# A two-layer decoder with its layers written out: parameters packed into one load, normalised rows transposed before g and b, transposes and modulation placed elsewhere

**Profiler page.** How to read it: one execution, slowest core, us unless ns; L and a number is a source line. 1 busy time by engine, 2 the same in 40 slices (tenths; PEclk the granted TensorE clock), 3 DMA queues, 4 the chain that set the end, 5 groups by cost and what they waited for, 6 DMA issues and landing times.

```text
span 1732.4 us, 24646 instructions
## 1 busy us (share of the span) xinstructions
PE 1646.2 (95%) x8854; PEld 910.4 (53%) x8920; DVE 660.9 (38%) x1242; ACT 432.4 (25%) x907; POOL 47.3 (3%) x53
## 2 busy tenths in 40 slices
PE   5999999899999999999969999989999999999996
PEld 3467775544444444444434877674444444444443
DVE  0774533432322322322377544352322322323325
ACT  1003321222222222222220144021222222222222
POOL 1000000200000000000020000020000000000000
PEclk9999999899999999999979999989999999999998
DMA  9999215299999999999749962236999999999980
GB/s 355 395 376 361 100 49 218 98 376 380 396 376 375 394 379 379 389 379 390 285 164 398 360 234 99 97 143 238 392 381 378 393 375 390 383 374 392 382 356 24
DMA packets 102119, 537.30 MB, mean 310 GB/s; under 512 B 9008, under 2 KB 9072, under 8 KB 51888
## 3 DMA queue, kind: packets, MB, share of 16 engines
q1 hardware_dynamic: 99760, 529.54, 76.8%
q0 software_dynamic: 2304, 7.05, 1.2%
HBM read 535.48 MB, written 1.06 MB: 310 GB/s over the span
## 4 chain that ended last, share of the span: by engine, by line
PE 92%; DVE 3%; ACT 2%; issue 1%; DMA 1%; SPq 1%; DVEq 0%; PEldq 0%; ACTq 0%
PE ps L493 90%; DMA ring<-in_w_ada 1%; PE ps L871 1%; ACT wide L921 1%; ACT uT L921 1%; SPq L376 0%; PE ps L696 0%; PE ps L873 0%; PE ps L552 0%; DVE wide L1260 0%; DVE wide L1248 0%; PE ps L898 0%; DVE mid L1336 0%; DVE wide L1246 0%; PE ps L658 0%
## 5 line engine op out<-in xcount | busy, mean ns | idle before, releaser
L493 PE MATMUL ps<-ring,mid 128*64 128x512 f32 (+1 forms) x2208 | 525.8, 597 | 6.9 <-DVE mid L1363 3.9
L493 PEld LDWEIGHTS ps<-ring,mid 128*64 128x64 f32 (+1 forms) x2208 | 177.4, 142 | 332.9 <-issue 331.2
L493 PE MATMUL ps<-ring,small 128*64 128x512 f32 (+1 forms) x1280 | 250.1, 561 | 6.4 <-DMA ring<-in_w_ada 6.4
L493 PEld LDWEIGHTS ps<-mid,wide 128*128 128x128 bf16 x1632 | 182.8, 145 | 71.9 <-issue 54.7
L493 PE MATMUL ps<-uT,ring 128*128 128x256 f32 (+1 forms) x1024 | 214.4, 369 | 3.3 <-ACT wide L921 3.3
L493 PE MATMUL ps<-mid,wide 128*128 128x256 bf16 x1632 | 205.2, 276 | 5.0 <-DVE mid L1353 2.6
L493 PEld LDWEIGHTS ps<-uT,ring 128*128 128x128 f32 x1024 | 181.0, 201 | 32.2 <-ACT wide L921 6.6
L493 PE MATMUL ps<-wide,small 128*128 128x512 bf16 x726 | 178.4, 378 | 6.9 <-ACT wide L921 3.1
L921 ACT ACTIVATE small<-ps 128x256 f32<-128x256 f32 (+2 forms) x170 | 68.8, 405 | 373.9 <-PE ps L493 360.4
L1390 DVE SCALAR_TENSOR_TENSOR wide<-ps,wslot,wide 128x512 f32<-128x512 f32 x128 | 96.1, 751 | 165.9 <-ACT wide L921 165.9
L921 ACT ACTIVATE wide<-ps,wslot 128x512 bf16<-128x512 f32 x128 | 88.0, 687 | 279.2 <-PE ps L493 279.2
(11 more groups left out here) (143 smaller groups left out, 870.0 us busy)
## 6 DMA issues: line engine op xcount, KB each, us to landing
ring<-in_w_exp_gate SPq DMA_DIRECT2D x128, 1024.0 KB, 8.0
ring<-in_w_exp_up SPq DMA_DIRECT2D x128, 1024.0 KB, 9.8
ring<-in_w_exp_down SPq DMA_DIRECT2D x128, 1024.0 KB, 7.4
ring<-in_w_ada SPq DMA_DIRECT2D x56, 1024.0 KB, 14.6
ring<-in_w_in SPq DMA_DIRECT2D x40, 1024.0 KB, 9.7
ring<-in_w_o SPq DMA_DIRECT2D x8, 1024.0 KB, 6.4
ring<-in_w_br_fox SPq DMA_DIRECT2D x4, 1024.0 KB, 12.7
ring<-in_w_br_dil SPq DMA_DIRECT2D x4, 1024.0 KB, 16.6
```

The lines of the kernel that those rows point to most:

```text
L493: return nc.tensor.matmul(dst, lhsT, rhs, start=start, stop=stop, **kw)
```

**Timings so far.**

| | before |
|---|---|
| median of 3 runs | 1730.34 us (1729.05 to 1732.27) |
| profiled execution | 1734.19 us, span 1732.4 us |
| mean granted TensorE clock | 0.975 |
| PE busy | 1646.2 us (95%) |
| DVE busy | 660.9 us (38%) |
| ACT busy | 432.4 us (25%) |
| POOL busy | 47.3 us (3%) |
| PE share of the chain that ended last | 92% |
| HBM traffic | 310 GB/s over the span |

**Reference program.**

```python
cs = jax.nn.silu(c)
for l in range(DEPTH):
    mod = cs @ w_ada[l] + b_ada[l]
    sh1, sc1, g1, sh2, sc2, g2 = [m[:, None, :] for m in jnp.split(mod, 6, axis=-1)]
    u = x * (1.0 + sc1) + sh1
    y = token_mixer(u, w_in[l], b_forget[l], b_gate[l], w_br_fox[l], w_br_dil[l], w_o[l])
    x = layer_norm(DN_ALPHA * x + (1.0 + g1) * y, ln_g[l, 0], ln_b[l, 0])
    u = (x * (1.0 + sc2) + sh2).reshape(B * S, D)
    y = moe(u, w_router[l], router_bias[l], w_exp_gate[l], w_exp_up[l], w_exp_down[l],
            w_sh_gate[l], w_sh_up[l], w_sh_down[l]).reshape(B, S, D)
    x = layer_norm(DN_ALPHA * x + (1.0 + g2) * y, ln_g[l, 1], ln_b[l, 1])

def layer_norm(x, g, b):
    mu = jnp.mean(x, axis=-1, keepdims=True)
    var = jnp.mean(jnp.square(x - mu), axis=-1, keepdims=True)
    return (x - mu) * lax.rsqrt(var + LN_EPS) * g + b
```

**Change tried.** The hardware loop over the layers is replaced by a Python loop, so each layer has its own instructions. A packed array of the small parameters of a layer, among them the eight forget columns of `w_in`, the router, g, b and the adaLN biases laid channels on partitions, is built on the host and loaded in one transfer; a second one holds c and the first two biases. ScalarE writes the normalised rows without g and b into `parts`, the transposes read these, and g and b are folded into the modulation (`modf`). VectorE still makes x with g and b, beside that. The first tile's transposes stand in the middle of the last `w_o` group or behind the last scatter, the second tile's ahead of the shared expert's second half or, for the next layer, inside its first projection. The forget logits are computed in four column groups and then summed. The remainders of the bf16 parts move from GpSimd to VectorE, and the first gather of a layer uses four banks.

```diff
...
+def packed(p):
+    rows = np.zeros((DEPTH, P, K_END), np.float32)
+    first = np.zeros((P, 3 * KT), np.float32)
+    b_ada = p["b_ada"].reshape(DEPTH, 6, P, KT)
+    for l in range(DEPTH):
+        r = rows[l]
+        r[:, K_WFF:K_GATE].reshape(P, KT, 32)[:, :, :NH] = p["w_in"][l][:, FF_COL:FF_COL + NH].reshape(P, KT, NH)
+        r[:, K_GATE:K_FORGET] = p["b_gate"][l].reshape(2 * KT, P).T
+        r[:, K_FORGET:K_ROUTER] = p["b_forget"][l][None, :]
+        r[:, K_ROUTER:K_RBIAS] = p["w_router"][l].reshape(P, KT * NE)
+        r[:, K_RBIAS:K_LN] = p["router_bias"][l][None, :]
+        for which in range(2):
+            for i, w in enumerate(("ln_g", "ln_b")):
+                a = K_LN + (2 * which + i) * KT
+                r[:, a:a + KT] = p[w][l, which].reshape(P, KT)
+        for i, (of, v) in enumerate((((l + 1) % DEPTH, 0), ((l + 1) % DEPTH, 1), (l, 3), (l, 4))):
+            r[:, K_ADA + i * KT:K_ADA + (i + 1) * KT] = b_ada[of, v]
+    first[:, 0:KT] = p["c"].reshape(P, KT)
+    for v in (0, 1):
+        first[:, (v + 1) * KT:(v + 2) * KT] = b_ada[0, v]
+    return rows, first
 def decoder(nc, x, c, w_ada, b_ada, w_in, b_forget, b_gate, w_br_fox, w_br_dil, w_o, ln_g, ln_b, w_router,
-            router_bias, w_exp_gate, w_exp_up, w_exp_down, w_sh_gate, w_sh_up, w_sh_down, consts, out):
...
-            with sp.Fori(0, DEPTH) as l:
-                sp.wait_ge(pass_ready, l + 1)
-                apart(sp)
-                base = sp.value_load(passi[0:1, 0:1], min_val=0, max_val=4 * (DEPTH - 1))
+            for l in range(DEPTH):
+                base = end if l else 0
...
-            def next_biases(l):
-                pool.dma_start(adab[:, :, :], b_ada.rearrange("l (v p t) -> l p v t", p=P, t=KT)[l][:, 0:2, :],
-                               allow_slow_non_contiguous=True).then_inc(adab_in, 16)
-            next_biases(0)
-            with pool.Fori(0, DEPTH) as l:
+            for l in range(DEPTH):
                 pool.wait_ge(x_ready, l * 4 + 2)
-                for dst, src in ((wff[:, :, :], w_in.rearrange("l (p t) n -> l p t n", t=KT)[l][:, :, FF_COL:FF_COL + NH]),
-                                 (bgate[:, :], b_gate.rearrange("l (g p) -> l p g", p=P)[l]),
-                                 (bforget[:, :], b_forget[l].partition_broadcast(P)),
-                                 (wrt[:, :, :], w_router.rearrange("l (p t) n -> l p t n", t=KT)[l]),
-                                 (rbias[:, :], router_bias[l].partition_broadcast(P))):
-                    pool.dma_start(dst, src, allow_slow_non_contiguous=True).then_inc(params_in, 16)
+                pool.wait_ge(red_used, reductions(l))
+                apart(pool)
+                pool.dma_start(prm[:, :], rows[l]).then_inc(params_in, 16)
+                for i, v in enumerate(GATES):
+                    pool.dma_start(gate1p[:, i, :], b_ada[l][v * D:v * D + D].partition_broadcast(P)).then_inc(gateb_in, 16)
...
-                pool.wait_ge(red_used, reductions(l))
-                apart(pool)
-                next_biases((l + 1) % DEPTH)
-                for v in range(2, 6):
-                    pool.wait_ge(red_ready, reductions(l, max(v - 3, 0)))
-                    apart(pool)
-                    pool.memset(parts[v % 2][:, :], 0.0).then_inc(zero_parts, 1)
-                    pool.wait_ge(zero_parts, l * 4 + v - 1)
-                    pool.dma_start(parts[v % 2][0:1, :], b_ada.unsqueeze(1)[l][:, v * D:v * D + D]).then_inc(bias_in[v % 2], 16)
...
-                pool.wait_ge(xp0_ready, l + 1)
-                pool.tensor_tensor(xrest, xs[:, :, :], xp[:, 0, :, :], ALU.subtract).then_inc(xr_ready, 1)
-                pool.wait_ge(xp1_ready, l + 1)
-                pool.tensor_tensor(xp[:, 2, :, :], xrest, xp[:, 1, :, :], ALU.subtract).then_inc(xp2_ready, 1)
-                pool.wait_ge(xp2_ready, l + 1)
...
+                        if v and h == 0 and i:
+                            column_reduced(ps[0], 0)
...
             pe.wait_ge(const_in, 16)
+            pe.wait_ge(x_in, 16)
             for tt in range(TT):
-                transpose_x(0, tt, tt + 1)
+                transpose_x(0, tt, xs[:, tt, :])
...
-            for v in (0, 1):
-                column_reduced(ps[v], v)
-            with pe.Fori(0, DEPTH) as l:
-                pe.wait_ge(pass_ready, l + 1)
-                apart(pe)
-                base = pe.value_load(passi[0:1, 0:1], min_val=0, max_val=4 * (DEPTH - 1))
+            column_reduced(ps[1], 1)
+            for l in range(DEPTH):
+                base = end if l else 0
...
                 def modulated(which, tt):
-                    pe.wait_ge(u_act, l * 6 + 3 * which + 2 + tt)
-                    if tt:
-                        pe.wait_ge(u_dve, l * 2 + which + 1)
+                    pe.wait_ge(u_act, l * 5 + (3 + which if which else 1) + tt)
+                    if tt or not which:
+                        pe.wait_ge(u_dve, l * 3 + (3 if which else 1 + tt))
...
+                def forget_rows():
+                    pe.wait_ge(params_in, l * 16 + 16)
+                    for t in range(KT):
+                        j = t % 4
+                        m = mm(ps[4][32 * j:32 * j + 32, 0:S], wff[:, t, :], uT[:, t, :], t < 4, t >= 4, tile_position=(0, 32 * j))
+                        if freed and t < KT - 1:
+                            free(m)
+                    m.then_inc(ffrows_ready, 1)
                 def forget_logits():
-                    pe.wait_ge(params_in, l * 80 + 80)
+                    pe.wait_ge(ffrows_copied, l + 1)
                     for tt in range(TT):
-                        for t in range(KT):
-                            m = mm(ps[4][:, tt * NH:tt * NH + NH], uT[:, t, tt * P:tt * P + P], wff[:, t, :], t == 0, t == KT - 1)
-                            if freed and t < KT - 1:
-                                free(m)
+                        m = mm(ps[4][:, S + tt * NH:S + tt * NH + NH], frows[:, tt * P:tt * P + P], cst[:, C_SEL:C_END])
                     m.then_inc(ff_ready, 1)
...
+                        if half and i == 4:
+                            forget_logits()
...
+                                    if l and i == 0 and half == 0 and t == KT // 2:
+                                        pe.wait_ge(n_ready, l * 4)
+                                        transpose_x(0, 1, parts[1])
                                     m = mm(bank[:, :], uT[:, t, half * P:half * P + P], w[:, t, :], t == 0, t == KT - 1)
...
-                        forget_logits()
+                        forget_rows()
...
+                            if tt and half and t == KT // 2:
+                                pe.wait_ge(n_ready, l * 4 + 1)
+                                transpose_x(1, 0, parts[0])
                             m = mm(ps[4 + 2 * tt + half][:, :], mergedT[:, t, tt * P:tt * P + P], w[:, t, :], t == 0, t == KT - 1)
...
                 freed += [slot_of(WO_AT) + i for i in range(2)] + [slot_of(WO_AT + 1) + i for i in range(2)]
-                transpose_x(1, 0, l * 4 + 3)
                 n = SHARED_AT
                 for tt in range(TT):
                     if tt:
-                        transpose_x(1, 1, l * 4 + 4)
+                        pe.wait_ge(n_ready, l * 4 + 2)
+                        transpose_x(1, 1, parts[1])
                     modulated(1, tt)
...
-                    elif quarter == 2:
+                    elif quarter == 2 and banks[0] is banks[1]:
                         pe.wait_ge(xg_dve, fills)
...
-                    if quarter == 2:
-                        pe.wait_ge(xg_act, fills + 1)
-                    gather((base * ROUNDS + l) * 2, fills + quarter // 2, 0, quarter, (GB, HB))
-                pe.wait_ge(xg_dve, fills + 2)
-                apart(pe)
+                    gather((base * ROUNDS + l) * 2, fills + quarter // 2, 0, quarter, first_banks[quarter // 2])
...
                         for t in range(KT):
+                            if t == 2 and q == 0:
+                                pe.wait_ge(xg_dve, n + 2 * l + 1)
                             if t == 6 and q % 2 == 0:
                                 pe.wait_ge(xg_dve, n + 2 * l + 2)
...
-                for tt in range(TT):
-                    transpose_x(0, tt, l * 4 + 5 + tt)
+                if l < DEPTH - 1:
+                    pe.wait_ge(n_ready, l * 4 + 3)
+                    transpose_x(0, 0, parts[0])
...
-            with act.Fori(0, DEPTH) as l:
-                act.wait_ge(pass_ready, l + 1)
-                apart(act)
-                base = act.value_load(passi[0:1, 0:1], min_val=0, max_val=4 * (DEPTH - 1))
-                def modulate(which, tt):
-                    act.wait_ge(red_used, reductions(l, 3 if which else 0))
-                    for b in range(tt, 2):
-                        act.wait_ge(xt_ready, l * 8 + which * 4 + 2 * tt + b + 1)
-                        for t in range(4 * b, 4 * b + 4):
```

(180 more changed lines are left out.)

91 lines of the change are left out of this document (37 added, 54 removed).

**Outcome.** The kernel now needs 2.4% less time.

The changed kernel takes 1688.57 us (median of 6 runs, 1686.49 to 1690.29); the kernel before takes 1729.23 us in 6 runs that include those beside it. The ratio is 0.9757 with a 95% interval of 0.9745 to 0.977: 41 us less. The prediction was 1704 us with a range of 1697 to 1714, so the direction was right and the gain was half as large again as forecast.

A forecast was written before the change was run, and what follows sets the result against it. TensorE, busy 95% of the span, was taken to bound the kernel, with gains at its waits. Terms 7.5 + 5 + 2.5 + 6 + 3 + 2 = 26 us off 1730.3 gave 1704 us, 8 times in 10 between 1697 and 1714.

The forecast's parts named there:

- The GpSimd subtractions: Routing: moved to VectorE, a 4.13 us VectorE subtraction and a 2.55 us selection wait shrink; 2.5 us, first layer only.
- The waits behind the output projection: Behind the output projection: TensorE's wait of 2.55 us for the modulation vanishes in both layers, 5 us.
- The first gather: First gather of each layer: separate banks remove its waits, 1.98 us and somewhat over 1 us; 6 us in all.
- The seam between the layers: Between the layers: projection starts some 9 us earlier but carries the second transposes, about 1.5 us; 7.5 us net.
- the overlap: First projection after the seam: it starts some 9 us earlier and loses only the second transposes, about 1.5 us, inside.
- The forget logits: Forget logits within the projections: computing them in column groups gives about 1 us a layer, 2 us in the sum.
- The start: Before the first projection: the 4.87 us lose about 3, half of the modulation and probably a table load.
- The end: End of the kernel: hardly moves, since its transposes go but the output transfer already set it.
- The feared slowdown of the expert rounds: Expert loops: moved waits might slow 16 rounds by 2 us each, then about 1736 us; chance of slower 0.03.

**Why the prediction was right in its direction and too small.**

**The main cause of the measured gain.** 23.2 of the 41 us come from the stretch between the output projection and the first expert matmul. With the remainders of x back on GpSimd, the first gather back in two banks and the first tile's transposes back behind the output projection, all three together, the kernel took 1711.74 us against 1688.57 us, and this stretch took 74.88 and 78.09 us in the two layers against 63.98 and 65.45 us. TensorE had stood still there for its operands and had run at half speed around these waits, and VectorE's routing chain had been held up by GpSimd; the three parts remove most of this. The prediction had put 13.5 us on them.

**The GpSimd subtractions: the step that missed most.** The prediction read one VectorE instruction of 4.13 us and gave 2.5 us for the move, in the first layer only, saying that the shared expert's matmuls fill the time in the second. With these subtractions alone on GpSimd again, tile by tile, the kernel took 1701.78 us, 13.2 us more. One add went from 0.29 to 5.66 us, and TensorE waited 4.69 and 6.19 us for the expert mask. The second layer of the kernel before was not free of this: TensorE waited 2.20 us for the mask there, which the prediction put at nothing, and the shared expert's sixteen matmuls behind it filled the time ahead of the gather only because they ran slow, 8.78 us for what took 7.08 us in the first layer. With three parts undone together, an addition and a comparison with two inputs in SBUF took 1.00 and 2.16 us beside GpSimd's passes instead of 0.19 and 0.29 us, while the sixteen MAX8 ahead of them, with one input, took 1.19 us with and without GpSimd. In the Trainium skill, "SBUF — State Buffer", section "Who interferes with whom", a VectorE instruction with two SBUF inputs contends with a GpSimd instruction that reads SBUF, and the order of issue decides which of the two blocks. The trace agrees: in the kernel before, the bias add, issued at 305.96 us, ended at 308.63 us, just behind the GpSimd subtraction that ran from 304.42 to 308.48 us.

**The waits behind the output projection: right in kind, mis-sized.** The prediction counted 2.55 us a layer, 5 us. With the transposes put back behind the projection the kernel took 1700.24 us, 11.7 us more. A wait of 2.61 us returned in each layer, as counted; the matmuls behind it, which the prediction left at one speed, took 4.75 us more in the first layer and 3.2 us more in the second, with a granted clock of 0.93 for the stretch in both, against 1.00 and 0.97. The term left out is half-speed work, at 1.2 GHz instead of 2.4 GHz. How much of it one wait causes stays open: the wait of 1.65 us for the second tile, with the transposes in their new place, was followed by no slow work in one profile and by up to 3.1 us of it in another.

**But the clock was not a gain by itself.** With the idle times of the kernel before filled by extra matmuls, the shared expert's matmuls came down from 9.94 to 7.75 us and the kernel still took 1737.39 us, longer than before, since TensorE then waited 7.36 us for VectorE. The clock paid only once VectorE's chain was short as well.

**The first gather: right.** 6 us were forecast for separate banks; with two banks again the kernel took 1695.15 us, 6.6 us more, 3.3 us a layer and no change of clock behind it. In the kernel before the first expert matmuls had also run slow behind these waits (30 records in 8.36 us, against 32 in 7.09 us), which the two banks alone did not bring back.

**The seam between the layers: half of it did not come, and another term hid it.** The prediction had the projection start about 9 us earlier, less some 1.5 us for the second tile's transposes, 7.5 us net. It did start 8.42 us earlier, but inside the first projection TensorE then waited 3.57 us for VectorE's sum of a modulation vector, which VectorE began only behind the second tile's modulation and passes, and the four matmuls behind this wait took 3.68 us instead of 1.88 us. From the end of the experts to the second group of the projection the changed kernel takes 38.89 us instead of 42.43 us, 3.5 us less. The step that failed is the overlap: what TensorE no longer waits for ahead of the projection it in part waits for inside it. How much of the rest is the loop's restart and how much the rows without g and b was not tried.

**The forget logits: 7.25 us in place of 2.** The prediction gave about 1 us a layer for computing them in column groups. The matmuls themselves went from 3.63 us to 1.07 us, and 0.51 us for their sum. The 64 records of the projection behind them took 14.3 us in place of 15.75 us, at a granted clock of 1.00 in place of 0.89. Every kernel here with the narrow matmuls shows the slow group behind them (15.75 us in both layers, and 15.63 and 15.42 us with the idle times filled), and none with the column groups does. No run changed the logits alone. Seam and logits together were forecast at 9.5 us; that they came to 10.8 us is luck, as two errors cancel.

**The start: half of it missed.** 3 us were forecast, from a shared modulation; 6.43 us came. With the small strided loads issued again the first projection started at 39.66 us instead of 35.95 us and the kernel took 1691.42 us, 2.85 us more. The prediction had left out that the packed load takes small transfers out of the way of the large ones: the last 2.7 us of the 6.43 us are what it described.

**Smaller terms.** The end was called still, and took 0.42 us more. The feared slowdown of the expert rounds did not come; the experts took 1.6 us less in each layer, which is the slow start named above. The first layer's projections also gained waits of 0.70 and 0.83 us that nobody forecast. The branches, which no part of the change touches, took 1.84 and 1.89 us less, with matmuls of 27.89 us in place of 29.54 and 29.58 us, at a clock of 1.00 instead of 0.94. With idle times filled in the kernel before, they took 27.89 us in the first layer too, though no filled wait stands ahead of them there, and with the three parts undone 27.89 us in the first layer and 29.58 us in the second. So this seems to be how the clock's drops happen to fall, and no run isolates it. "TensorE: Matmul & The Clock Gate" in the Trainium skill, in its part 1, says that the number of slow matmuls at a kernel's start varies from run to run. What is seen here lies in the branches; no run here shows it for the start.

**What to carry to other kernels.**

Where a busy engine waits at several places close together, price the slow matmuls behind a wait as well: compare the same group's duration at both granted clocks in the profile, and ask whether a slow group hides a second chain that then shows. When GpSimd and VectorE both read SBUF, look for small VectorE instructions that end with a GpSimd one; each is a delay of up to a whole GpSimd pass, or of several that run back to back, and it moves to whichever instruction stands there when timing shifts. When work starts earlier, look in its later parts for the operands that do not come earlier with it: a stretch whose length hardly changed can hold a gain and a loss. Undo parts alone and together: the three parts of the routing stage cost 31.5 us undone one at a time and 23.2 us undone at once, so their single prices must not be added.

**What the runs showed of the hardware that was not expected.**

- A small amount of strided traffic takes a third or more off the rate of large transfers while it lasts: with 0.34 MB in small loads 407 and 408 GB/s became 246 and 280 GB/s over six microseconds, with the DMA engines as busy as without them.
- Filling idle TensorE time with matmuls restored full speed (7.75 us for 9.94 us), and the kernel took 0.35% longer.
- A VectorE addition of 16 elements a partition took 1.00 us instead of 0.19 us beside a GpSimd pass, and the MAX8 right ahead of it, in the same pass, were not slowed.
- A VectorE add, issued during the second of four GpSimd passes that ran back to back, did not end with that pass: it took 5.66 us and ended with the fourth.
- A VectorE cast of 128x128 elements to bf16 took 1.43 us instead of 0.23 us in the kernel before, beside a GpSimd memset that ran from 322.02 to 323.40 us.
- Behind 32 matmuls of 8 columns, in which TensorE did not stand still, the projection ran slow: 15.75 us in place of 14.3 us, at a granted clock of 0.89.
